# Eight of the output projection's 16 k tiles by seven block products in place of eight, on 2x2 blocks

### Which function is being tuned?

```python
D_MODEL = 2048; BATCH = 1; SEQ = 512; DEPTH = 2
...
def hybrid_layer(x, norm_g, w_in, rel_bias, sinks, w_out, cos, sin):
    b, s, _ = x.shape
    h = rmsnorm(x, norm_g)
    proj = jnp.einsum('bsd,de->bse', h, w_in)
    aq, ak, av, ag, bq, bk, bv, bg = jnp.split(proj, SPLITS, axis=-1)
    ya = chunk_relbias_attention(...)
    ya = ya.reshape(b, s, A_WIDTH) * jax.nn.silu(ag)
    ...
    yb = swa_sink_gqa(qb, kb, ...)
    yb = yb.reshape(b, s, B_WIDTH) * jax.nn.silu(bg)
    y = jnp.einsum('bse,ed->bsd', jnp.concatenate([ya, yb], axis=-1), w_out)
    return x + y
...
def reference(x, norm_g, w_in, a_rel_bias, b_sinks, w_out, final_norm_g):
    cos, sin = rope_tables(x.shape[1])
    for l in range(DEPTH):
        x = hybrid_layer(x, norm_g[l], w_in[l], a_rel_bias[l], b_sinks[l], w_out[l], cos, sin)
    return rmsnorm(x, final_norm_g)
```

### Which lines change?

In output pairs 2 to 7 of layer 0 and 2 to 6 of layer 1 (a pair is two output tiles), k tiles 0 to 7 are taken two at a time. Two k tiles, two output tiles and two groups of 256 tokens form a 2x2 by 2x2 block product, and it is done in seven block products of 256 columns in place of eight, each still of three matmuls. The sums of the activations' blocks (`sum_y`) are made once for each layer, in place in `xy`, and split in two parts; the sums of the weights' blocks (`sum_w`) are made by VectorE for each pair and each two k tiles, ahead of the split. Four of the seven products go straight to, or are accumulated in, the banks of the outputs or in half banks of their own; `sum_of_products` puts them together with the residual, and `add_products` adds the rest. K tiles 8 to 15 stay as they were. Chunks of both kinds alternate. Besides this, x and the output have layouts in memory that are contiguous in each partition, the first loads of x and of the weights are cut and ordered otherwise, and the first tile of each layer uses another PSUM bank.

```diff
+SUM_FIRST = 2
+SUM_END = (OUT_TILES // 2, OUT_TILES // 2 - 1)
+SUM_K = 4
+CHUNKS = (("s", 0), ("s", 1), ("p", 0), ("s", 2), ("p", 1), ("s", 3), ("p", 2), ("p", 3))
+BLOCKS = 7 * P
+PLAIN = 4 * P
...
+W11, W12, S3, W22, S1, S2, S4 = range(7)
...
+        def place(i):
+
+            kind, n = CHUNKS[i]
+            if kind == "s":
+                return slice(n % 2 * BLOCKS, (n % 2 + 1) * BLOCKS)
+            return slice(2 * BLOCKS + n * PLAIN, 2 * BLOCKS + (n + 1) * PLAIN)
+
+        def block_of(buf, n, b):
+            first = n % 2 * BLOCKS + b * P
+            return buf[:, first:first + P]
...
+        def y_sum(part, j):
+
+            i, r = divmod(j, 2)
+            buf = (k_f, v_st, arena, arena)[i]
+            first = (2048 if i == 3 else 0) + (part * 2 + r) * SEQ
+            return buf[:, first:first + SEQ]
+
+        def sum_banks(o):
+            return (ps_proj, ps_t) if o % 2 else (ps_o, ps_s)
...
+            def load_place(l, o, i, lows):
+
+                n = tile0(l) + IN_TILES + 2 * o
+                sp.wait_ge(w_lo_done, (n - 2) * PTS + lows)
+                kind, c = CHUNKS[i]
+                first = place(i).start
+                sp.dma_start(raw_f[:, first:first + PLAIN], w[n + (kind == "p")][:, c * PLAIN:(c + 1) * PLAIN]
+                             ).then_inc((sum_in[c % 2] if kind == "s" else plain_in[c]), 16)
+
+            def load_out(l):
+                exchange(l, 1)
+                for o in range(SUM_FIRST, SUM_END[l]):
+                    if o > SUM_FIRST:
+                        exchange(l, o - 1)
+
+                    order = (((0, 4), (1, 4), (2, 8), (4, 8), (6, 8), (7, 8)) if o == SUM_FIRST else
+                             ((2, 3), (0, 4), (4, 5), (1, 6), (6, 7), (7, 8)))
+                    for i, lows in order:
+                        load_place(l, o, i, lows)
+                    for par in range(2):
+                        sp.sem_inc(w_in[par], 16)
+                    load_place(l, o, 3, 9)
+                    load_place(l, o, 5, 10)
+                exchange(l, SUM_END[l] - 1)
+                n = tile0(l) + IN_TILES + 2 * SUM_END[l]
+                for s, lows in ((0, 6), (1, 8)):
+                    sp.wait_ge(w_lo_done, (n - 2) * PTS + lows)
+                    sp.dma_start(w_raw[:, s, :], w[n + s]).then_inc(w_in[s], 16)
+                if l < LAST:
+                    for j in (OUT_TILES - 2, OUT_TILES - 1):
+                        sp.wait_ge(x_ready, (l + 1) * KT + j + 1)
+                        sp.dma_start(xs[j * P:(j + 1) * P, :], xy[:, j, :]).then_inc(x_stored, 16)
+                else:
+                    exchange(l, OUT_TILES // 2 - 1)
...
+            def sum_products(L, o, n):
+
+                (c1, c2), (pa, pb) = sum_banks(o)
+                (c11, c12), (c21, _) = left_right(c1), left_right(c2)
+                (p1, p6), (p5, p7) = left_right(pa), left_right(pb)
+                y_hi = [left_right(act_hi[:, 2 * n + r, :]) for r in range(2)]
+                y_lo = [left_right(act_lo[:, 2 * n + r, :]) for r in range(2)]
+                t_hi = [left_right(y_sum(0, 2 * n + r)) for r in range(2)]
+                t_lo = [left_right(y_sum(1, 2 * n + r)) for r in range(2)]
+                products = ((p1, W11, y_hi[0][0], y_lo[0][0]), (c11, W12, y_hi[1][0], y_lo[1][0]),
+                            (c12, S4, y_hi[1][1], y_lo[1][1]), (c21, W22, t_hi[1][0], t_lo[1][0]),
+                            (p5, S1, t_hi[0][0], t_lo[0][0]), (p6, S2, t_hi[1][1], t_lo[1][1]),
+                            (p7, S3, t_hi[0][1], t_lo[0][1]))
+                for dst, b, hi, lo in products:
+
+                    first = n == 0 and b in (W11, W12, W22, S1)
+                    wh = block_of(hi_f, n, b)
+                    mm = pe.matmul(dst, wh, hi, start=first, stop=False, skip_group_check=True)
+                    if b == W11 and n == SUM_K - 1 and o == OUT_TILES // 2 - 1:
+                        mm.then_inc(rows_done, 1)
+                    pe.matmul(dst, wh, lo, start=False, stop=False, skip_group_check=True)
+                    mm = pe.matmul(dst, block_of(lo_f, n, b), hi, start=False, stop=n == SUM_K - 1 and dst is not c11,
+                                   skip_group_check=True)
+                mm.then_inc(multiplied, 1)
+
+            def plain_products(L, o, i, j):
+                (c1, c2), _ = sum_banks(o)
+                first = place(i).start
+                for r, dst in enumerate((c1[:, :], c2[:, :])):
+                    for k in range(2):
+                        row = 2 * SUM_K + 2 * j + k
+                        cols = slice(first + (2 * r + k) * P, first + (2 * r + k + 1) * P)
+                        mm = pe.matmul(dst, hi_f[:, cols], act_hi[:, row, :], start=False, stop=False, skip_group_check=True)
+                        if j == 3 and k == 0 and o == OUT_TILES // 2 - 1:
+                            mm.then_inc(rows_done, 1)
+                        pe.matmul(dst, hi_f[:, cols], act_lo[:, row, :], start=False, stop=False, skip_group_check=True)
+                        mm = pe.matmul(dst, lo_f[:, cols], act_hi[:, row, :], start=False, stop=j == 3 and k == 1,
+                                       skip_group_check=True)
+                if j < 3:
+                    mm.then_inc(multiplied, 1)
+                else:
+                    mm.then_inc(proj_done, 2)
+
+            def sum_pair(L, o):
+
+                pe.wait_ge(x_ready, (L + 1) * KT + 2 * o - 2)
+                for i, (kind, n) in enumerate(CHUNKS):
+                    if kind == "s" and o == SUM_FIRST:
+                        pe.wait_ge(y_sum_lo, (L * SUM_K + n + 1) * 2)
+                    pe.wait_ge(w_lo_done, (tile0(L) + IN_TILES + 2 * o) * PTS + i + 1)
+                    if kind == "s":
+                        sum_products(L, o, n)
+                    else:
+                        plain_products(L, o, i, n)
...
-                with pe.Fori(1, OUT_TILES // 2 - (L == LAST)) as o:
-                    for s in range(2):
-
-                        pe.wait_ge(x_ready, L * KT + (o * 2 + (KT + s - 1)))
-                        for pt in range(PTS):
-                            project(O + o * 2, s, pt, count=rows_done if s == 1 and pt < PTS - 1 else None)
+                for s in range(2):
+                    pe.wait_ge(x_ready, L * KT + (KT + s + 1))
+                    for pt in range(PTS):
+                        project(O + 2, s, pt)
+                for o in range(SUM_FIRST, SUM_END[L]):
+                    sum_pair(L, o)
...
+            def hi_y_sums(L, first, last):
+                for n in range(first, last):
+                    act.wait_ge(y_summed, (L * SUM_K + n + 1) * 4)
+                    for j in (2 * n, 2 * n + 1):
+                        copy(y_sum(0, j), xy[:, j, :]).then_inc(y_sum_hi, 1)
+
+            def hi_place(l, o, i):
+                kind, n = CHUNKS[i]
+                if kind == "s":
+                    act.wait_ge(w_summed, (nth(l, o) * SUM_K + n + 1) * 4)
+                else:
+                    act.wait_ge(plain_in[n], (nth(l, o) + 1) * 16)
+
+                if i < 3 and o == SUM_FIRST:
+                    act.wait_ge(proj_done, tile0(l) + IN_TILES + 2 * o + (i == 2))
+                elif i in (0, 1):
+                    act.wait_ge(multiplied, nth(l, o - 1) * 7 + (4, 6)[i])
+                elif i in (3, 5):
+                    act.wait_ge(multiplied, nth(l, o) * 7 + (1 if i == 3 else 2))
+                copy(hi_f[:, place(i)], raw_f[:, place(i)]).then_inc(w_hi_done, 1)
+
+            def out_sums(l):
+                square(l + 1, 2, 1, 0)
+                hi_y_sums(l, 3, 4)
+                for i in range(2):
+                    hi_place(l, SUM_FIRST, i)
+                for o in range(SUM_FIRST, SUM_END[l]):
+                    if o > SUM_FIRST:
+                        square(l + 1, 2 * o - 2, o - 1, 0)
+                    square(l + 1, 2 * o - 1, o - 1, 1)
+                    for i in range(2 if o == SUM_FIRST else 3, len(CHUNKS)):
+                        hi_place(l, o, i)
+                    if o + 1 < SUM_END[l]:
+                        hi_place(l, o + 1, 0)
+
+                    act.wait_ge(x_ready, (l + 1) * KT + 2 * o)
+                    act.wait_ge(multiplied, nth(l, o) * 7 + 6)
+                    copy(w1[:, 0:SEQ // 2], sum_banks(o)[1][0][:, 0:SEQ // 2]).then_inc(p1_copied, 1)
+                    if o + 1 < SUM_END[l]:
+                        hi_place(l, o + 1, 1)
+                        hi_place(l, o + 1, 2)
+                n = tile0(l) + IN_TILES + 2 * SUM_END[l]
+                act.wait_ge(w_in[0], n * 8 + 16)
+                for c in range(PTS):
+                    copy(w_hi[:, 0, chunk(c)], w_raw[:, 0, chunk(c)]).then_inc(w_hi_done, 1)
...
-            def last_residual(L):
-
-                dve.wait_ge(proj_done, tile0(L) + 1)
-                dve.wait_ge(res_in[1], L * (OUT_TILES // 2 * 16))
```

(179 more changed lines are left out.)

35 lines of the change are left out of this document (21 added, 14 removed).

### What does the profiler show before the change?

The page is one execution under the profiler, slowest core; times in us unless marked ns, Lnnn a source line. Parts: engine busy times, 40 slices in busy tenths (PEclk is TensorE's granted clock), DMA queues, the critical chain, the costliest instruction groups (busy, mean ns, idle before and its releaser), DMA issues.

```text
span 1641.1 us, 24163 instructions
## 1 busy us (share of the span) xinstructions
PE 1626.9 (99%) x7818; PEld 1363.8 (83%) x7818; DVE 948.6 (58%) x2056; ACT 846.1 (52%) x1880; POOL 92.1 (6%) x74
## 2 busy tenths in 40 slices
PE   8999999999999999999999999999999999999997
PEld 7888888888888888888888888888888888888887
DVE  7655555555577777333455555555556677873334
ACT  7555555555546666222445555655545566652222
POOL 0000000000122200000000000000002212000000
PEclk9999999999999999999999999999999999999998
DMA  7233222232322322534332232222323233233334
GB/s 250 90 95 108 85 80 89 91 112 78 101 90 93 117 80 92 178 133 148 110 121 78 89 114 89 89 77 89 105 97 97 91 97 109 77 119 131 125 107 159
DMA packets 43041, 175.67 MB, mean 107 GB/s; under 512 B 5424, under 2 KB 11856, under 8 KB 26208
## 3 DMA queue, kind: packets, MB, share of 16 engines
q1 hardware_dynamic: 42656, 174.52, 31.1%
q10 hardware_dynamic: 288, 0.29, 0.1%
q0 software_dynamic: 32, 0.08, 0.0%
HBM read 161.68 MB, written 8.47 MB: 104 GB/s over the span
## 4 chain that ended last, share of the span: by engine, by line
PE 98%; DMA 1%; DVE 0%; SPq 0%; DVEq 0%; ACT 0%; issue 0%; ACTq 0%
PE ps_proj L484 28%; PE ps_proj L486 28%; PE ps_proj L485 28%; PE ps_o L546 2%; PE ps_t L536 2%; PE ps_s L528 1%; PE ps_s L527 1%; PE ps_o L586 1%; PE ps_s L561 1%; PE ps_t L572 1%; PE ps_o L484 1%; PE ps_o L486 1%; PE ps_o L485 1%; DMA xy<-xT 1%; PE ps_o L514 0%; PE ps_t L662 0%
## 5 line engine op out<-in xcount | busy, mean ns | idle before, releaser
L484 PE MATMUL ps_proj<-act_hi,w_hi 128*128 128x512 f32 x2016 | 796.0, 395 | 3.0 <-DVE act_lo L1081 3.0
L486 PE MATMUL ps_proj<-act_hi,w_lo 128*128 128x512 f32 x2016 | 788.2, 391 | 0.0
L485 PE MATMUL ps_proj<-act_lo,w_hi 128*128 128x512 f32 x2016 | 786.8, 390 | 0.0
L1080 DVE TENSOR_TENSOR w_lo<-w_raw,w_hi 128x512 fp32r<-128x512 f32 x528 | 374.7, 724 | 159.0 <-ACT w_hi L742 150.6
L742 ACT ACTIVATE w_hi<-w_raw 128x512 fp32r<-128x512 f32 x528 | 316.6, 622 | 251.8 <-PE ps_proj L486 239.1
L486 PEld LDWEIGHTS ps_proj<-act_hi,w_lo 128*128 128x128 f32 x2016 | 378.7, 188 | 81.3
L484 PEld LDWEIGHTS ps_proj<-act_hi,w_hi 128*128 128x128 f32 x2016 | 379.3, 188 | 74.9 <-issue 1.9
L485 PEld LDWEIGHTS ps_proj<-act_lo,w_hi 128*128 128x128 f32 x2016 | 379.6, 188 | 71.9
L808 ACT ACTIVATE probs<-probs,nmax 128x128 f32<-128x128 f32 (+3 forms) x128 | 71.9, 562 | 111.0 <-DVE nmax L1143 108.9
L742 ACT ACTIVATE probs<-probs,rden 128x128 f32<-128x128 f32 (+3 forms) x128 | 72.1, 563 | 107.0 <-DVE rden L1164 107.0
L1345 DVE TENSOR_TENSOR xy<-ps_proj,temp 128x512 f32 (+1 forms) x29 | 20.1, 692 | 165.1 <-PE ps_proj L486 165.1
(11 more groups left out here) (120 smaller groups left out, 1270.5 us busy)
## 6 DMA issues: line engine op xcount, KB each, us to landing
w_raw<-w SPq DMA_DIRECT2D x131, 1024.0 KB, 4.8
temp<-temp SPq DMA_DIRECT2D x72, 64.0 KB, 4.0
strips<-ext SPq DMA_DIRECT2D x16, 256.0 KB, 5.8
temp<-xT SPq DMA_DIRECT2D x16, 256.0 KB, 2.6
xs<-xy SPq DMA_DIRECT2D x16, 256.0 KB, 2.4
temp<-xs SPq DMA_DIRECT2D x16, 256.0 KB, 2.6
strips<-ext SPq DMA_DIRECT2D x16, 224.0 KB, 5.8
xy<-xT SPq DMA_DIRECT2D x3, 1024.0 KB, 12.4
```

The lines of the kernel that those rows point to most:

```text
L484: pe.matmul(dst, wh, act_hi[:, k, :], start=start, stop=False)
L485: pe.matmul(dst, wh, act_lo[:, k, :], start=False, stop=False)
L486: return pe.matmul(dst, wl, act_hi[:, k, :], start=False, stop=stop)
L1080: return nc.vector.tensor_tensor(dst, src, hi, ALU.subtract)
```

### How fast was the old version?

| | before |
|---|---|
| median of 3 runs | 1643.37 us (1643.11 to 1645.12) |
| profiled execution, its own time | 1643.31 us |
| its span | 1641.1 us |
| TensorE matmul busy | 1626.9 us (99%) |
| weight loads busy | 1363.8 us (83%) |
| VectorE busy | 948.6 us (58%) |
| ScalarE busy | 846.1 us (52%) |
| GpSimd busy | 92.1 us (6%) |
| chain that ended last | PE 98%, DMA 1% |
| granted TensorE clock | 0.997 |

### What was predicted before the run?

TensorE was taken to set the pace in the output projection, with VectorE keeping ahead. 1643.4 - 8.9 (products) + 1.5 (end of layer 0) - 0.5 (start and end) = 1635.5 us, range 1631.0 to 1640.5.

### Faster or slower?

New time over old: 0.9981, so close to no change.

| | before | after |
|---|---|---|
| median | 1643.36 us (1642.65 to 1645.12, 16 runs) | 1640.05 us (1639.5 to 1642.04, 16 runs) |
| ratio to before, 95% interval | | 0.9981 [0.9974, 0.9988] |
| span of the profiled execution | 1641.1 us | 1637.8 us |
| TensorE matmul busy | 1626.9 us | 1621.0 us |
| VectorE busy | 948.6 us (58%) | 1050.9 us (64%) |

The kernel is 3.3 us faster, 0.2%. Forecast were 1635.5 us with a range from 1631.0 to 1640.5: the time lies inside the range, but less than half of the forecast gain of 7.9 us arrived.

What follows compares the result with a forecast made beforehand.

Steps and rivals of the forecast that it cites:

- the 1.5 us allowed for the end of layer 0: End of layer 0: late act_hi rows and VectorE's one queue of recombination and lower parts were allowed 1.5 us of loss.
- a fuller queue on VectorE: End of layer 0: recombination, next weights' and next activations' lower parts in one VectorE queue; shares the 1.5 us.
- rows of act_hi released late: End of layer 0: act_hi rows are released late; shares the 1.5 us, with no size of its own.
- What the products save: Output projection: 10.02 us in place of 10.83 per pair, 0.81 us less, 8.9 us over 11 pairs.
- VectorE in the steady part: Output projection: VectorE needs 17.5 us per pair against TensorE's 20.85, 84%, tight but no steady stall.
- The start and the end: Start and end of the kernel: contiguous input and output layouts and new load order may give back about 0.5 us.
- The term of the seam: Where layer 0 ends and layer 1 begins: the 1.5 us added to the forecast time.

Runs made afterwards that it cites:

- the cheap skip: Kernel before, with a branch over 191 instructions at the end of VectorE's layer loop that layer 0 skips, no work added; 1643.47 us, ratio 1.0002.

### Why was the prediction wrong in size?

**The main cause of the missing gain is the seam between the layers.** Forecast were 1635.5 us, measured 1640.05. The change saves 8.1 us in the products and gives 6.6 us back at one place, where layer 0 ends and layer 1 begins. There TensorE stands for 4.8 us, and the twelve matmuls behind take 4.4 us where they take 2.9 without a fall of the clock (first chunk from 817.72 to 822.13 us of the span; 814.85 to 817.71 us in a kernel with a skip of only 5 instructions, where TensorE had waited 1.6 us). The greater part of it comes from where the code stands, not from work: on VectorE, layer 0 has to jump over the 203 instructions of layer 1's block products before it jumps back to the loop's start. With those instructions behind the loop and nothing else changed, VectorE's pause fell from 3.71 to 0.34 us, TensorE's wait from 4.8 to 1.4 us, the clock stayed up, and the kernel took 1634.89 us in place of 1640.05: 5.2 us of a loss of 6.6.

With a skip of 5 instructions in that place it took 1635.08 us, so a branch over little code costs next to nothing. Moving the code also shortened the jump back, and the two jumps were not separated. A skip of 191 instructions put into the kernel before cost VectorE only 0.87 us, so the 3.4 us are the price in this program and no general one. The Trainium skill, "Runtime: NRT & Kernel Launch", Instruction fetch mechanics, says that a taken branch to code outside of what the engine has at hand waits until that code is fetched. The trace agrees in so far as 6 packets of the kind "instruction" were moved on DMA queue 14 in the 8 us from the last upper part on, 4 with the code behind the loop, and 5 with the cheap skip; that VectorE waited for one of them is not shown.

**Why it came to TensorE's account.** The wait is what VectorE needs less the lead that it has. From the end of ScalarE's last upper part (w_hi) of the next layer's weights to VectorE's first lower part of the activations (act_lo) are 3.67 us before and 6.81 after, and 0.90 us more until TensorE starts. The lead, from that same upper part to TensorE's end of the layer, was 818.06 - 810.49 = 7.57 us before and is 812.76 - 810.01 = 2.75 after. So before there were 3.0 us to spare, and after 6.81 + 0.90 - 2.75 = 4.96 us are missing. The lead shrank because ScalarE makes these upper parts behind its copy out of ps_t, for which it waits until 807.55 us, when only two plain chunks, 24 matmuls or 5.4 us, are left in the layer; before, a whole tile of 10.9 us was left. With the code behind the loop, 3.45 + 0.90 - 2.75 = 1.60 us are missing. Measured were 1.60 us from the end of the last matmul's 0.23 us to the first of layer 1 (the profile calls 1.44 us of it idle).

**The step that failed** is the 1.5 us allowed for the end of layer 0. One of its reasons, a fuller queue on VectorE, was right and of the right size: without the skip the wait was 1.4 us, and 1.0 us when VectorE's first parts of layer 1 also stood ahead of the jump back. The other, rows of act_hi released late, was not what ended the wait: the first row was there at about 812.4 us, before VectorE was done with the weight parts at 813.12. What the step left out were the jump over the new branch (3.4 us) and the clock behind a wait of that length (1.5 us); with them the seam cost 6.6 us. The diff showed the first: two unrolled branches at the end of a loop body.

**What the products save** was nearly right: the claim was 0.81 us per pair and 8.9 in all, from 0.226 us for a matmul of 512 columns and 0.119 for one of 256; measured are 0.227 and 0.120 us, 0.74 us per pair and 8.1 in all. The block products alone save 0.83 us per pair; what the claim left out is 0.09 us at the three returns to 512 columns. That half the columns cost 53% of the time, and so seven block products in place of eight, for half the k tiles, save only 3.4% of a pair (0.74 of 21.76 us), held. The Trainium skill, "TensorE: Matmul & The Clock Gate", Part 1, gives the columns at 2.4 GHz and about 2.5 ns on top of them. Here it is 0.120 - 256 / 2400 = 0.013 us, five times as much, and the measurement decides.

**VectorE in the steady part** was put at 84% of TensorE's time and measured at 69%, and TensorE never waited for it in the eleven pairs. That it would keep ahead was right, with more room than thought.

**The start and the end** were put at 0.5 us and gave 1.85: 0.9 and 0.95. The end's part is the output's layout: with both layouts put back the last VectorE instruction ended 4.1 us ahead of the end of the span again, not 3.25. The start's 0.9 us is from one pair of profiles: the matmul behind the first mean square came at 40.98 and 41.55 us in two profiles with the old start, and at 39.55 to 40.40 in five with the new start and layouts. With both layouts put back it came at 41.47, at a clock of 0.91 in the first 20 us.

Together: 8.9 claimed and 8.1 found; 1.5 allowed and 6.6 found; 0.5 claimed and 1.85 found; 8.1 - 6.6 + 1.85 = 3.3 us. The term of the seam alone takes 5.1 us off the forecast gain of 7.9.

### What carries over to other kernels?

When a change unrolls code within a loop, look at what each engine has to jump over where the iterations meet, and put code that only the last iteration runs behind the loop. Count the seam as a race of its own, the moment at which the next layer's operands can be made against the work that is then left on the bounding engine, and add the matmuls at half clock if the wait is long (here behind 4.8 us, and not behind 1.6). When products are traded for fewer but narrower ones, take the price from the distance of starts at the new width, not from the count of columns.

### What was not expected of the hardware?

- Skipping 203 instructions took VectorE 3.4 us in one program (with a jump back that was longer by as many) and skipping 191 took 0.87 us in another; skipping 5 took 0.17 us. The length of the code passed over doesn't give the price alone.
- Where only the jump back, or a short skip with it, stands between, VectorE took much the same time from the end of the last part it waited for to its first of the next layer (3.67, 3.45, 3.62 and 3.86 us), but of this only 2.03, 0.34, 0.51 and 2.39 us show as idle time. That the jump hides under work that VectorE has already been given fits this, but was not tested.
- A wait of 4.8 us was followed by matmuls 0.42 us apart in place of 0.23, twelve in 4.41 us; behind waits of 1.4 and 1.6 us in the same place twelve took 2.81 and 2.86. Waits between these were not tried.
